# A hybrid layer: block 0's recurrent part moved into the first projection

## The chip, the cores and the metric

The kernel runs on one core of one Trainium2 chip. The metric is device microseconds from the start of the program to its end.

## What is computed

One layer on x of 1024 tokens by 1024 channels, all in float32:

```python
h = rms_norm(x, norm1_w);  proj = h @ w_in              # 3592 columns
o_sb  = rms_norm(stick_breaking_attention(sq, sk, sv))  # 8 heads of 64, blocks of 128 queries
qkv   = silu(causal_depthwise_conv(gdn_qkv, 4 taps))    # gated delta net: 4 heads of 128
o_gdn = rms_norm(gated_delta_net(l2(gq), l2(gk), gv, log_decay, write)) * silu(gdn_gate)
x = x + concat(o_sb, o_gdn) @ w_out
x = x + peer_ffn(rms_norm(x, norm2_w))   # 8 heads; 16 of 128*128 experts per head and token
```

The delta net works in chunks of 64 tokens and carries a state: within a chunk it solves a unit lower triangular system, then `v_new = u - w @ state`, `o = q_dec @ state + intra @ v_new`, `state = state * exp(g_last) + k_dec^T @ v_new`. The expert part gathers, for every token, 128 rows of `u_table` and 128 rows of `v_table`.

## The kernel before

The tokens are eight blocks of 128, and two blocks make a segment. A segment is projected, then its blocks are mixed (recurrent part, attention, output projection, queries and top-k); segment 1 is projected after block 1 is mixed. Each engine has its own program, written out in order, and the engines wait for each other's counters (semaphores). From block 1 on a table of numbers, the points, puts expert work of the block before between the steps; the first projection and block 0 have no points.

**The first projection** (`projection(0)`, one loop on each engine: SP L561, ACT L859, DVE L1212, PE L1677). `w_in` comes in 14 pairs of 256 columns, so there are 28 chunks of 128 columns (256 wide for kinds a and z) in the order of `PAIRS`. Kinds: g (queries and keys of the delta net: convolution, silu, norm), v (its values: convolution, silu, turned to token order), s (queries and keys of the attention: norm), a (its values), z (the gate: silu). Pass n of the loop is a pipeline: PE multiplies chunk n; ACT copies it out (L864 or L869); DVE convolves it; ACT and DVE do the silu of chunk n - 1 (ACT L879 to L883, DVE L1234) and n - 2 (ACT L888, DVE L1240); PE sums the squares of chunk n - 4 for its norm (the norm matmul); ACT takes ln and exp of them for chunk n - 5 (L905, L907); DVE finishes the norm of chunk n - 6 (L1249 to L1264) or copies it (L1266) and counts `normed`; PE turns a v chunk n - 7 and ACT copies it (L914). PSUM banks: `mm_bank` has two for chunks (tensor zz), `ss_bank` three for norm matmuls, so PE waits for `normed` up to chunk m - 3 before the norm matmul of chunk m = n - 4:

```python
if c >= 3:
    pe.wait_ge(normed, NCH * g + m - 2)
pe.wait_ge(squared, NORMS * g + c + 1)
```

SP stores every chunk to scratch in DRAM. Once the g and v chunks are stored it loads block 0's tiles back from there (`gdn_loads(0)`: ab_in, gkT, gqT, gv).

**The recurrent part** (the first half of `mixing(b)`: ACT L958 to L993, DVE L1285 to L1353, PE L1736 to L1791). Its pieces end at the names start 0 to 2, level 0 to 4 and state 0 and 1: sums of the log decays, diagonals, a spread of them with ones (128x512), the pair products of keys and queries, the decay (DVE's t_dt, ACT's exp, L967), five levels of the triangular solve (PE, ACT copy L978, PE, DVE L1335 and L1337), u and w, two state steps, and the copy out to hn_t (L991).

**Behind it in block 0.** ACT issues the loads of `w_out` (its own queue) in slices of 512 KB: five after L993, one in the attention, the last two after the attention's products. PE turns the two tables of sub keys (`sub_in`, into va) in the attention and ahead of the output projection, and ACT copies them (`sub_copy`, L929). SP loads the gate, the attention's q, k and v tiles, then the query weights `w_q` (8 MB in one load, L657, into the space the first projection used), waits for them, and issues seven of fourteen copies of `w_in` to a packed scratch `d_w` (`w_save`, L554); then x for block 0 (L635), the store of h (L637), the loads of block 1, and the other seven copies. The first gather of expert rows (POOL L735) waits for block 0's top-k. Segments 1 to 3 take their weights from `d_w`.

## Time and profile before

| | us |
|---|---|
| median of 3 runs (lowest, highest) | 3424.34 (3419.84, 3424.97) |
| the profiled execution | 3428.76 |
| its span, first to last instruction | 3426.8 |
| busy in the span: PE, DVE, ACT, POOL | 2366.0, 2307.4, 905.0, 2281.4 |
| moved by DMA, mean | 1258.29 MB, 367 GB/s |

Times in rows are microseconds of the profiled execution from the span's start. An instruction group has its engine, line, operation and what it writes and reads; in brackets the idle time ahead of it and who ended that. Matmuls are pipelined, so their rows overlap by a tail. The granted clock is 1.00 at TensorE's 2.4 GHz and 0.50 at 1.2 GHz.

### The profile page before, as it was taken

What the parts mean: (1) busy time and instruction counts of PE and PEld (TensorE: products, weight loads), DVE (VectorE), ACT (ScalarE), POOL (GpSimd) and SP (SyncE); (2) the same over time, 40 slices, a digit from 0 to 9 for tenths busy, and PEclk for the clock granted to TensorE, in tenths of its full rate; (3) what the DMA queues carried; (4) which work ended last, traced back from release to release, by engine and by line L of the source; (5) the groups of instructions that cost most, each with busy time, mean ns of one, the idle gap of its engine ahead of it and who ended that gap; (6) DMA issues with size and microseconds to landing.
All of it is one profiled execution on the core that took longest, in us unless ns stands there. A gap on an engine that the chain in (4) does not pass through costs nothing.

```text
span 3426.8 us, 44703 instructions
## 1 busy us (share of the span) xinstructions
PE 2366.0 (69%) x15137; PEld 1299.2 (38%) x15137; DVE 2307.4 (67%) x5581; ACT 905.0 (26%) x2550; POOL 2281.4 (67%) x2091
## 2 busy tenths in 40 slices
PE   7777646976847767768668867668757863344477
PEld 6556523654324345444244345444224420000011
DVE  3538888777787777767877777768786676444400
ACT  3423212332213223323124222324123311111122
POOL 1003875666767777776777777677777777777675
PEclk9989767988968879879778879879868875555555
DMA  5466898999999999999999999999999999999999
GB/s 158 135 237 203 305 348 309 397 381 377 354 336 395 408 388 413 409 407 404 394 366 400 408 392 413 408 406 407 407 363 401 408 398 352 400 409 409 409 402 370
DMA packets 401554, 1258.29 MB, mean 367 GB/s; under 512 B 43629, under 2 KB 107186, under 8 KB 394930
## 3 DMA queue, kind: packets, MB, share of 16 engines
q0 software_dynamic: 294912, 1073.87, 80.8%
q1 hardware_dynamic: 87986, 139.62, 11.4%
q10 hardware_dynamic: 18432, 41.95, 3.3%
q8 instruction: 123, 2.02, 0.2%
q14 instruction: 101, 0.83, 0.1%
HBM read 1232.18 MB, written 37.78 MB: 371 GB/s over the span
## 4 chain that ended last, share of the span: by engine, by line
POOL 24%; DMA 21%; PE 20%; DVE 20%; issue 9%; ACT 3%; DVEq 2%; ACTq 1%; SPq 0%; POOLq 0%
POOL u_ring L735 12%; PE zz L1616 12%; POOL v_ring L752 11%; DMA v_ring<-in_peer_v,idxT 9%; DMA u_ring<-in_peer_u,idx 8%; DVE u_ring L1170 6%; PE va L1616 3%; DMA u_ring<-in_peer_v,idxT 2%; PE rr L1616 2%; PE ox L1616 2%; POOL u_ring L752 1%; PE rr L1620 1%; DVE work L1503 1%; DVE work L1227 1%; DVE work L1446 1%
## 5 line engine op out<-in xcount | busy, mean ns | idle before, releaser
L735 POOL DMA_INDIRECT u_ring<-in_peer_u,idx x1024 | 1176.9, 1149 | 723.8 <-DVE work L1510 283.9
L752 POOL DMA_INDIRECT v_ring<-in_peer_v,idxT x960 | 1035.5, 1079 | 377.5 <-issue 235.7
L1170 DVE SCALAR_TENSOR_TENSOR u_ring<-u_ring,hn_t 128x1024 f32<-128x1024 f32 x896 | 1066.1, 1222 | 195.0 <-DMA u_ring<-in_peer_u,idx 190.8
L1616 PE MATMUL va<-v_ring,column 128*32 128x256 f32 x7680 | 769.4, 503 | 604.0 <-DMA v_ring<-in_peer_v,idxT 547.5
L1616 PE MATMUL zz<-work 128*128 128x256 f32 (+3 forms) x2880 | 649.6, 385 | 54.3 <-DVE work L1347 17.6
L1616 PEld LDWEIGHTS va<-v_ring,column 128*32 128x32 f32 x7680 | 196.9, 125 | 1143.1 <-DMA v_ring<-in_peer_v,idxT 902.0
L1616 PEld LDWEIGHTS zz<-work 128*128 128x128 f32 (+1 forms) x2880 | 477.6, 206 | 249.0 <-issue 139.6
L815 ACT ACTIVATE column<-onehot,wT 128x32 f32<-128x32 f32 x1024 | 284.8, 315 | 785.3 <-PE va L1616 749.6
L1170 DVE SCALAR_TENSOR_TENSOR u_ring<-u_ring,zz 128x1024 f32<-128x1024 f32 x128 | 156.2, 1221 | 170.0 <-DMA u_ring<-in_peer_u,idx 170.0
L1616 PE MATMUL rr<-work,later 128*128 128x512 f32 x144 | 97.3, 786 | 49.6 <-DVE work L1366 34.3
L1572 DVE TENSOR_TENSOR y_buf<-va,y_buf 128x1024 f32<-128x1024 f32 x8 | 9.8, 1220 | 171.8 <-PE va L1616 171.8
L1616 PE MATMUL zz<-w_q_t,work 128*128 128x512 f32 x224 | 112.1, 649 | 0.0
L1616 PE MATMUL rr<-w_q_t,work 128*128 128x512 f32 x224 | 106.2, 618 | 0.0
L1616 PE MATMUL ox<-work 128*128 128x64 f32 (+1 forms) x704 | 100.4, 299 | 5.6 <-ACT work L1013 5.6
L1616 PEld LDWEIGHTS ox<-work 128*128 128x128 f32 x704 | 93.0, 211 | 25.2 <-issue 25.0
L1363 DVE SCALAR_TENSOR_TENSOR work<-zz,work 128x512 f32<-128x512 f32 x72 | 49.4, 686 | 48.7 <-ACT work L1005 48.6
L1616 PE MATMUL va<-u_ring,column 128*32 128x256 f32 x512 | 63.5, 595 | 22.5 <-DMA u_ring<-in_peer_v,idxT 17.2
L1616 PE MATMUL rr<-work 128*128 128x128 f32 x512 | 73.0, 291 | 7.4 <-DVE work L1337 5.0
L1170 DVE DVE_READ_ACCUMULATOR u_ring<-u_ring,hn_t 128x1 f32 x896 | 73.6, 82 | 0.0
L752 POOL DMA_INDIRECT u_ring<-in_peer_v,idxT x64 | 60.0, 937 | 19.5 <-issue 17.1
L1616 PEld LDWEIGHTS rr<-work 128*128 128x128 f32 x512 | 66.7, 205 | 13.6 <-DVE work L1337 6.3
L1013 ACT ACTIVATE work<-work 128x512 f32<-128x512 f32 x72 | 45.0, 629 | 90.6 <-DVE work L1381 60.7
(314 smaller groups left out, 2745.5 us busy)
## 6 DMA issues: line engine op xcount, KB each, us to landing
work<-d_w SPq DMA_DIRECT2D x42, 1024.0 KB, 9.1
work<-in_w_out ACTq DMA_DIRECT2D x64, 512.0 KB, 9.7
u_ring<-in_peer_u,idx POOLq DMA_INDIRECT x1024, 11.8
v_ring<-in_peer_v,idxT POOLq DMA_INDIRECT x960
d_w<-in_w_in SPq DMA_DIRECT2D x14, 1024.0 KB, 12.9
work<-d_kT SPq DMA_DIRECT2D x36, 256.0 KB
work<-d_v SPq DMA_DIRECT2D x36, 256.0 KB, 6.7
w_q_t<-in_peer_w_q SPq DMA_DIRECT2D x1, 8192.0 KB, 25.6
```

Of the source, the lines that this page charges most:

```text
L735: g.indirect_dma_start(u_ring[:, n % RU, :], None, u_rows, bass.IndirectOffsetOnAxis(idx[b % 2][:, s:s + 1], 0)).then_inc(u_landed[n % RU] ...
L752: g.indirect_dma_start(v_row(n), None, v_rows, bass.IndirectOffsetOnAxis(idxT[b % 3][:, t:t + 1], 0)).then_inc(v_landed[slot] if slot < RV ...
L815: a.activation(column[:, m % RC, :], onehot[:, 31 - g:63 - g], ACT.Copy, scale=wT[b % 2][:, 32 * k + g:32 * k + g + 1]).then_inc(column_do ...
L1013: a.activation(att_u[hg], att_u[hg], ACT.Exp).then_inc(w_done, 1)
L1170: v.scalar_tensor_tensor(u_ring[:, m % RU, :], u_ring[:, m % RU, :], 1.0, token, ALU.mult, ALU.mult, accum_out=dots[:, s:s + 1]).then_inc( ...
L1227: last = v.scalar_tensor_tensor(areas[g].s_ring[n % 7], areas[g].cb[c % 2][:, k:k + ST], vecs[:, w[k]:w[k] + 1], areas[g].s_ring[n % 7], A ...
L1363: sp = v.scalar_tensor_tensor(att_sp[hg], bank(zz, hg), 0.0, att_l[hg], ALU.max, ALU.add)
L1446: v.max_index(top_i[:, h, c, 8:16], top_v[:, h, c, 8:16], sc[:, h, c, :])
L1503: v.tensor_reduce(e[:, of], hot[half], AX.X, ALU.add)
L1572: v.tensor_tensor(y_buf[:, :], va[:, :], y_buf[:, :], ALU.add).then_inc(y_done, 1)
L1616: return t_.matmul(out_, lhsT, rhs, start=start, stop=stop, skip_group_check=True)
L1620: last = t_.transpose(dst[:, c * P:(c + 1) * P], src[:, c * P:(c + 1) * P], ident[:, :])
```

## The change

The first projection gets an order of its own, `FIRST_PAIRS`, with the g and v chunks in the first 16 places; the other segments keep `PAIRS`. The counts that were functions of one order become methods of a class `Chunks`, and `ORDERS[g]` is the order of segment g. In segment 0 the first block's half of each g and v chunk is written straight into the tiles of the recurrent part (gqT, gkT, gv), and its decay and write columns into ab_in; only the second block's half is stored, and `gdn_loads(0)` is gone. The recurrent part becomes a generator, `recurrent(b)`, that yields at its names. For block 0 every engine calls it for one piece at the end of each pass from n = 22 (`RECUR0`) on; for other blocks `mixing(b)` runs it through as before. Since the recurrent part holds zz and rr, chunks from n = 22 go to one bank of va, and the norm matmuls of s chunks to two banks in turn (va and ox), with the wait for `normed` one further on. The sub keys are turned and copied in passes 5 and 6. `w_q` lands in eight loads of 1 MB: two during pass 26, three after the last chunk's matmuls and stores were issued, three behind the gate's load. All fourteen copies of `w_in` are issued after block 0's h, seven ahead of the loads of block 1 and seven behind them. Wait counts follow from this.

The core of the diff (q_load, k_load, v_load and gate_load are the lines of `attention_loads` and `key_loads`, each in a function):

```diff
+FIRST_PAIRS = [("v", 0), ("g", 0), ("a", 0), ("v", 1), ("g", 1), ("a", 1), ("g", 2), ("g", 3), ("s", 0), ("s", 1), ("s", 2),
+               ("s", 3), ("z", 0), ("z", 1)]
+NCH = 2 * NP
...
+ORDERS = [Chunks(FIRST_PAIRS)] + [Chunks(PAIRS)] * (NSEG - 1)
...
+FIRST_VA = 22
+RECUR0 = 22
...
-        mm_bank = [bank(zz, 0)[:, 0:ST], bank(zz, 1)[:, 0:ST]]
-        ss_bank = [bank(rr, 0)[:, 0:ST], bank(rr, 1)[:, 0:ST], bank(ox, 0)[:, 0:ST]]
+        def mm_bank(g, n):
+            return bank(va, 0)[:, 0:ST] if g == 0 and n >= FIRST_VA else bank(zz, n % 2)[:, 0:ST]
+
+        def ss_bank(g, c):
+            if g == 0 and c >= 2 * GH:
+                return (bank(va, 1) if c % 2 == 0 else bank(ox, 0))[:, 0:ST]
+            return (bank(rr, 0), bank(rr, 1), bank(ox, 0))[c % 3][:, 0:ST]
...
+                    if g == 0 and n == o.norm_end + 6:
+                        stored_to(o.norm_end)
+                        q_load(0)
+                        k_load(0, 0)
+                        v_load(0, 0)
...
+                        if kind == "g" and g == 0:
+                            sp.dma_start((d_gqT, d_gkT)[c // 4][1, :, c % 4, :],
+                                         areas[g].o_ring[m % 4][:, P:ST]).then_inc(o_stored[m % 4], 16)
...
+                    if g == 0 and n == o.z0 + 2:
+                        for k in range(6, KC):
+                            q_weights(k)
...
-                        gdn_loads(0)
...
+            def q_weights(k):
+                sp.dma_start(w_q_sb[:, k, :], peer_w_q[0][P * k:P * k + P, :]).then_inc(wq_landed, 16)
...
+            sp.wait_ge(projected, NCH)
+            for k in range(3):
+                q_weights(k)
...
-            attention_loads(0)
-            sp.wait_ge(projected, NCH)
-            sp.dma_start(w_q_sb, peer_w_q[0].rearrange("(k p) n -> p k n", p=P)).then_inc(wq_landed, 16)
-            sp.wait_ge(wq_landed, 16)
-            for j in range(NP // 2):
-                w_save(j)
+            for n in range(2):
+                sp.wait_ge(tok_stored[n], 16 * (TOKS // 2))
+            sp.wait_ge(ab_stored, 16)
+            gate_load(0)
+            for k in range(3, 6):
+                q_weights(k)
...
+                    if b == 0:
+                        for j in range(NP // 2):
+                            w_save(j)
...
+                        if g == 0:
+                            a.activation(heads(gv, GH)[:, o.ch[m][1], :], tr_bank[:, 0:P], ACT.Copy)
+                            a.activation(areas[g].tok_ring[t % 2][:, P:ST], tr_bank[:, P:ST], ACT.Copy).then_inc(turned_copied, 1)
...
+                    if g == 0 and n in (5, 6):
+                        sub_copy(n - 5)
+                    if g == 0 and n >= RECUR0:
+                        next(first, None)
...
-                act.wait_ge(gdn_landed, 64 * (b + 1))
+                if b:
+                    act.wait_ge(gdn_landed, 64 * b)
...
+                if b:
+                    for name, k in recurrent(b):
+                        at(name, k)
...
+                        if kind == "g" and g == 0:
+                            kept = heads((gqT, gkT)[ck // 4], GH)[:, ck % 4, :]
+                            v.scalar_tensor_tensor(kept, areas[g].s_ring[m % 7][:, 0:P], scale, t0[:, 0:P], ALU.mult, ALU.mult)
+                            v.scalar_tensor_tensor(areas[g].o_ring[m % 4][:, P:ST], areas[g].s_ring[m % 7][:, P:ST], scale, t0[:, P:ST],
+                                                   ALU.mult, ALU.mult).then_inc(normed, 1)
...
+                    if g == 0 and n >= RECUR0:
+                        next(first, None)
...
+                        if g == 0 and n >= FIRST_VA:
+                            pe.wait_ge(fold_copied, 2)
+                            pe.wait_ge(evacuated, n)
...
+                        if g == 0 and c >= 2 * GH:
+                            pe.wait_ge(fold_copied, 2)
+                            pe.wait_ge(normed, m - 1)
+                        elif c >= 3:
                             pe.wait_ge(normed, NCH * g + m - 2)
...
+                    if g == 0 and n in (5, 6):
+                        pe.wait_ge(vecs_ready, 2)
+                        pe.wait_ge(sub_landed, 32)
+                        if n == 6:
+                            pe.wait_ge(fold_copied, 1)
+                        turn(va[:, :], sub_in[n - 5], PH).then_inc(fold_turned, 1)
+                    if g == 0 and n >= RECUR0:
+                        next(first, None)
...
+            def recurrent(b):
                 weights_read()
                 pe.wait_ge(g_split, b + 1)
+                if b == 0:
+                    pe.wait_ge(ab_sum, 1)
+                    pe.wait_ge(turned_copied, TOKS)
...
-                    pe.wait_ge(wq_landed, 16)
+                    pe.wait_ge(wq_landed, 16 * KC)
```

On PE, where the projection ends and the recurrent part of block 0 begins (names: w_q_t holds the projection's tiles, work the recurrent part's; mean is the norm matmul of s chunks, ones x 512 the spread), before:

```order
L1616 MATMUL zz<-v_ring,w_q_t 128x256 x16
L1616 MATMUL ox<-ab_in,upto 128x4
L1616 MATMUL ox<-sm,ones 128x8
L1616 MATMUL zz<-work,ones 128x512 x2
L1620 MATMUL ox<-ident,work 128x128 x4
L1616 MATMUL rr<-work 128x128 x8
L1620 MATMUL ox<-ident,work 128x128 x4
L1616 MATMUL zz<-work 128x128 x8
```

On PE after, from the chunk of pass 24 to the level of pass 26:

```order
L1698 MATMUL va<-w_q_t 128x256 x8
L1698 MATMUL va<-w_q_t,mean 128x256
L1702 MATMUL ox<-ident,work 128x128 x4
L1698 MATMUL va<-w_q_t 128x256 x8
L1698 MATMUL ox<-w_q_t,mean 128x256
L1698 MATMUL zz<-work 128x128 x8
L1698 MATMUL rr<-work 128x128 x4
L1698 MATMUL va<-v_ring,w_q_t 128x256 x8
L1698 MATMUL va<-w_q_t,mean 128x256
L1698 MATMUL zz<-work 128x128 x8
```

Each chunk and each norm matmul now stands between two pieces of the recurrent part.

On ACT after, pass 24 and the start of pass 25 (L915 is the copy out of a chunk, L949 the square, L956 and L958 ln and exp of the norm, L1019 the exp of the decay, L930 to L934 the silu of a z chunk):

```order
L915 ACTIVATE w_q_t<-va 128x256
L949 ACTIVATE w_q_t<-w_q_t 128x256
L956 ACTIVATE w_q_t<-ox 128x256
L958 ACTIVATE w_q_t<-w_q_t 128x256
L1019 ACTIVATE work<-work 128x512
L1025 ACTIVATE work<-work,ab_in 128x128 x4
L1025 ACTIVATE work<-work,sm 128x128 x8
L1027 ACTIVATE work<-ox 128x512
L915 ACTIVATE w_q_t<-va 128x256
L930 ACTIVATE w_q_t<-w_q_t 128x256
L932 ACTIVATE w_q_t<-w_q_t 128x256
L934 ACTIVATE w_q_t<-w_q_t 128x256
```

The decay's exp, which before had no projection work ahead of it, now stands behind the copy out of chunk 24 and three passes of norms.

On SP's queue, before, from the last stores of the first projection to block 0's h:

```order
L579 DMA d_gate<-w_q_t 128x256 x4
L626 DMA work<-d_gate 128x512
L629 DMA work<-d_qT 128x512
L613 DMA work<-d_kT 128x512
L616 DMA work<-d_v 128x512
L657 DMA w_q_t<-in_peer_w_q 128x8x2048
L554 DMA d_w<-in_w_in 1024x1x256 x7
L635 DMA work<-in_x 128x1024
L637 DMA d_h<-work 128x1024
```

and after:

```order
L645 DMA work<-d_qT 128x512
L639 DMA work<-d_kT 128x512
L642 DMA work<-d_v 128x512
L616 DMA d_gate<-w_q_t 128x256 x3
L636 DMA w_q_t<-in_peer_w_q 128x2048 x3
L648 DMA work<-d_gate 128x512
L636 DMA w_q_t<-in_peer_w_q 128x2048 x3
L679 DMA work<-in_x 128x1024
L681 DMA d_h<-work 128x1024
L569 DMA d_w<-in_w_in 1024x1x256 x7
```

The tiles of the attention are loaded earlier in the queue, six of the eight query weight loads stand where the one load stood, around the gate's, and x and h go ahead of the copies.

## Rows read from the trace of the kernel before

**Rows 1.** Windows: span, busy time PE, PEld, DVE, ACT, POOL, granted clock, DMA share, GB/s.

```profile
140.00:158.50 18.50, 7.33 (x34) 6.09 (x33) 9.95 (x27) 9.13 (x24) 0.00 (x0) 0.81 0.31 97
158.50:175.00 16.50, 7.84 (x32) 5.24 (x32) 9.71 (x21) 6.14 (x17) 0.00 (x0) 0.71 0.89 334
...
209.40:320.60 111.20, 85.30 (x577) 69.90 (x577) 65.90 (x274) 35.85 (x75) 8.66 (x9) 0.92 0.54 182
...
592.00:3426.00 2834.00, 1967.94 (x13010) 989.90 (x13008) 1915.47 (x4487) 733.36 (x2135) 2067.86 (x1891) 0.76 1.01 394
```

**Rows 2.** The chain that ended last, 158 to 233: start, duration, engine, tile, line.

```profile
158.55 0.16 DVE sm L1286
...
162.09 3.52 PE zz L1616 x4
...
173.23 1.13 PE ox L1620 x4
...
196.31 0.70 DVE work L1337
...
208.77 0.60 ACT hn_t L991
...
231.39 1.71 PE va L1620 x8
```

**Rows 3.** Timeline of PE, 80 to 193: start, duration, line, operation [idle before <-releaser].

```profile
80.28 0.41 PE L1620 MATMUL ox<-ident,w_q_t 128*128 128x128 f32 x2 [1.66 <-ACT w_q_t L914]
...
97.56 0.70 PE L1616 MATMUL ox<-w_q_t,ones 128*128 128x256 f32 x2 [2.62 <-DVE w_q_t L1264]
...
118.59 3.62 PE L1616 MATMUL zz<-w_q_t 128*128 128x256 f32 x16
124.08 1.12 PE L1616 MATMUL rr<-w_q_t,ones 128*128 128x256 f32 x2 [1.88 <-DVE w_q_t L1264]
...
165.87 1.95 PE L1616 MATMUL rr<-work 128*128 128x128 f32 x16
...
175.13 2.05 PE L1616 MATMUL zz<-work 128*128 128x128 f32 x8 [0.78 <-DVE work L1323]
...
181.43 1.45 PE L1616 MATMUL zz<-work 128*128 128x128 f32 x8
...
185.60 1.13 PE L1616 MATMUL zz<-work 128*128 128x128 f32 x8
...
189.45 1.13 PE L1616 MATMUL zz<-work 128*128 128x128 f32 x8
```

**Rows 4.** Timeline of ACT, a z chunk near the projection's end.

```profile
140.02 0.38 ACT L864 ACTIVATE w_q_t<-zz 128x256 f32<-128x256 f32 x1 [4.04 <-PE zz L1616]
...
141.46 0.42 ACT L883 ACTIVATE w_q_t<-w_q_t 128x256 f32<-128x256 f32 x1
```

**Rows 5.** Timeline of DVE, the same z chunk, and the sum that makes h.

```profile
141.91 0.43 DVE L1234 SCALAR_TENSOR_TENSOR w_q_t<-w_q_t 128x256 f32<-128x256 f32 x1 [8.35 <-ACT w_q_t L883]
...
143.93 0.43 DVE L1264 SCALAR_TENSOR_TENSOR w_q_t<-w_q_t 128x256 f32<-128x256 f32 x1
...
247.18 1.22 DVE L1411 TENSOR_TENSOR work<-zz,work 128x1024 f32<-128x1024 f32 x1 [15.00 <-PE zz L1616]
```

**Rows 6.** Windows of 1 us, columns as in Rows 1: the granted clock.

```profile
124.00:125.00 1.00, 0.92 (x3) 0.74 (x4) 0.62 (x3) 0.69 (x2) 0.00 (x0) 0.62 0.04 11
172.00:173.00 1.00, 0.00 (x0) 0.00 (x0) 0.93 (x2) 0.00 (x0) 0.00 (x0) 0.51 0.94 393
```

**Rows 7.** DMA queues, 210 to 222: packets, MB, share. q10 is ACT's, q1 SP's.

```profile
q10 hardware_dynamic: 797, 2.94, 64.1%
q1 hardware_dynamic: 1007, 1.38, 33.2%
```

**Rows 8.** DMA queues, 165 to 186, while the query weights land.

```profile
q1 hardware_dynamic: 1055, 8.32, 95.7%
```

**Rows 9.** Timeline of SP's queue: the first seven copies of w_in.

```profile
187.65 16.55 SPq L554 DMA_DIRECT2D d_w<-in_w_in  x7
```

More of the change, by code:

```diff
@@ L44 @@
 NP = len(PAIRS)
-CH = [(kind, 2 * c + j) for kind, c in PAIRS for j in range(2)]
-NCH = len(CH)
+FIRST_PAIRS = [("v", 0), ("g", 0), ("a", 0), ("v", 1), ("g", 1), ("a", 1), ("g", 2), ("g", 3), ("s", 0), ("s", 1), ("s", 2),
+               ("s", 3), ("z", 0), ("z", 1)]
+NCH = 2 * NP
 PW = 2
@@ L126, in token_turn_pending @@
 def token_turn_pending(n):
-    return any(0 <= m < NCH and needs_tokens(m) for m in (n - 7, n - 8))
+    return any(0 <= m < NCH and ORDERS[1].needs_tokens(m) for m in (n - 7, n - 8))
 SHARES = {"start": ((6, 6, 6), (7.2, 6, 6)),
@@ L899, in projection @@
                     m = n - 5
-                    if 0 <= m < NCH and CH[m][0] in "gs":
-                        c = norm_count(m) - 1
+                    if 0 <= m < NCH and o.ch[m][0] in "gs":
+                        c = o.norms(m) - 1
                         act.wait_ge(summed, NORMS * g + c + 1)
@@ L1096, in mixing @@
                 at("top", 4)
+            first = recurrent(0)
             x_squares(0)
@@ L1325, in mixing @@
                 level(1)
[L1326 removed]
+                yield "start", 2
                 for lv in range(1, 6):
@@ L1337, in mixing @@
                     v.tensor_tensor(t_TT, t_TT, bank(rr, 0), ALU.subtract).then_inc(tt_ready, 1)
-                    at("level", lv - 1)
+                    yield "level", lv - 1
                 dve.wait_ge(uw_copied, b + 1)
-                if b % SEG == 0:
+                if b and b % SEG == 0:
                     for n in range(2):
@@ L1354, in mixing, with at, midway @@
                     last.then_inc(state_ready, 1)
-                    at("state", c)
+                    yield "state", c
+            def mixing(b):
+                t0 = steps_before(b)
+                mix = hn_t[b % 2][:, :]
+                def at(name, k):
+                    if b:
+                        point(name, b, k)
+                def midway(share):
+                    if b:
+                        between(share)
+                g_next = segment_before(b + 1) if b + 1 < NB else None
+                if b:
+                    for name, k in recurrent(b):
+                        at(name, k)
                 for j in range(b + 1):
@@ L1577, in _ @@
             vectors()
-            projection(0)
             v.memset(g_sel, 0.0)
             dve.drain()
+            first = recurrent(0)
+            projection(0)
             for b in range(NB):
@@ L1771, in mixing @@
                 weights_read()
+                if b == 0:
+                    pe.wait_ge(normed, ORDERS[0].norm_end)
                 pe.wait_ge(uw_copied, b + 1)
@@ L1791, in mixing, with at, midway @@
                 pe.wait_ge(og_copied, b + 1)
+            def mixing(b):
+                t0 = steps_before(b)
+                def at(name, k):
+                    fold_to(FOLD_PLAN.get((name, b, k), 0))
+                    if b:
+                        point(name, b, k)
+                def midway(share):
+                    if b:
+                        between(share)
+                if b:
+                    for name, k in recurrent(b):
+                        at(name, k)
                 def scores(j):
@@ L1913, in _ @@
             x_turns(0)
+            first = recurrent(0)
             projection(0)
```

307 lines of the change are left out of this document (154 added, 153 removed).

## The prediction

> **What bounds the kernel now.** I read the windows by stage first [rows 1]. From 592 us to the end the DMA engines are full (share 1.01, 394 GB/s): expert rows are being gathered, and no stage ahead of that is as full. That long stage is started by data, not by the clock, so I carry a microsecond gained or lost ahead of it through to the end unchanged. Ahead of it, I looked for what the change touches: the chain of waits [rows 2] enters block 0's recurrent part at 158.55 (DVE L1286) and leaves it at 208.77 + 0.60 = 209.4 (ACT L991). I call that last moment G. These 50.8 us are a ping-pong of PE, DVE and ACT in which no engine is full: in the first 16.5 us PE is busy 7.84 and DVE 9.71 [rows 1]. In the tail of the first projection just before, PE is busy only 7.33 of 18.5 us. So there is idle time to put the one into the other; the question is whether the order of waits lets it be used.
>
> **The change part by part.** The sum is the new G against 209.4, and then what shifts behind G. I count in steps, pass n of the projection's loop, and in the order of after each engine does its projection work of step n first and then its piece of the recurrent part.
>
> *Chunks 0 to 21.* Chunk 22 starts at 118.59 before [rows 3]. In after the same 22 chunks run ahead of it in another order. Added on PE: two turns of the sub keys, 8 transposes each. The row of one at half clock is 1.71 [rows 2], so 0.88 at full, 1.76 for both. Removed: two of twelve norm matmuls at 0.43, 0.86. Waits for norms: four in before, between 1.64 and 2.62 (the largest is in [rows 3]), 7.8 in all; after the first chunks hold fewer norms, and I leave one of 2.4, by that same row, and 0.2 of small ones. Waits for a copied token chunk: one of 1.66 before [rows 3]; two in after, and longer, since the second chunk of a v pair now has g chunks just ahead of it: ACT's copy out, three silu passes, an exponent and two norm passes at a pitch of 0.48 ((141.46 - 140.02)/3, [rows 4]), then the token copy in two halves, 0.6: 7 x 0.48 + 0.6 = 3.95 each. Sum: 1.76 - 0.86 + (2.6 + 7.9) - (7.8 + 1.66) = +1.9. Chunk 22 starts at about 120.5.
>
> *Steps 22 to 27, where chunk and recurrent piece alternate.* A chunk is about 3.5 us in a stream (3.62 with its tail, [rows 3]).
> Step 22: chunk 3.5, norm matmul 0.43, the two small sums 0.8: 4.7.
> Step 23: 3.5 + 0.43, a wait of 0.7 for DVE's diagonals, the spread (3.52 at half clock [rows 2], 1.75 at full), the turn and the pair products 2.2: 8.6.
> Step 24: the decay. Before, 7.6 us lie between the spread's end, 165.61, and the turn at 173.23 [rows 2]. About 2.0 of them hide behind chunk 24. The other 5.6 begin with an exponent that ACT may only do after it has copied chunk 24 out and done three passes more, 1.85 after the chunk's end. So 3.5 + 1.85 + 5.6 + 0.6 for the turn = 11.6, and PE stands idle some 7 us of it.
> Step 25 is the first with a z chunk behind it, and here every engine waits in turn. The chunk, 3.5; ACT's copy and three passes until DVE can start, 141.91 - 140.02 = 1.89; DVE's silu argument and the norm of a chunk six back, 143.93 + 0.43 - 141.91 = 2.45 [rows 4, 5]. PE's norm matmul now waits for exactly that norm (the wait is normed at m - 1 where it was m - 2, since two banks serve instead of three), 0.44. Then one level of the solve, 189.45 - 185.60 = 3.85 [rows 3], with nothing of the next chunk inside it, since PE takes the next chunk after the level. Sum 12.1. Steps 26 and 27 have the silu product besides, one more DVE pass like the one at 141.91, 0.43: 12.5 each.
> So steps 22 to 27 take 4.7 + 8.6 + 11.6 + 12.1 + 25.0 = 62.0.
>
> *Behind step 27.* Two levels, 7.7, and 1.15 since DVE has the last two norms between them; from the end of the last level (196.31 + 0.70) to G it is 12.4 [rows 2]. Together 21.2. New G at full clock: 120.5 + 62.0 + 21.2 = 203.7, against 209.4: 5.7 us gained out of 50.8. The rest goes to the z chunks, which no longer run as a tail of 18.5 us but one after another with the levels.
>
> *TensorE's clock.* The granted clock is at half, 0.51, from 172 on [rows 6], PE having been idle since 165.87 + 1.95 = 167.8, and the first level then takes 181.43 - 175.13 = 6.3 in place of 3.85 [rows 3]. A gap of 1.88 ahead of 124.08 saw a fall too, to 0.62, one of 2.62 none [rows 3, 6]. In after PE idles 7 us in step 24 and about 4.4 us in each of steps 25 to 27, between chunk and norm matmul. I take a fall in step 24 as certain; it costs half of chunk 25's first 3 us or so and of the turn, 2.2. For the three gaps behind it I bound the cost from 0 to 2.45 + 0.44 = 2.9 each, and take 1.9, as the gaps are shorter than the 5.4 of before: 5.7. The two 3.95 gaps of chunks 8 and 14: from 0 to 1.7 each; I take 0, since of the shorter gaps before only one fell. New G: 203.7 + 7.9 = 211.6, that is +2.2.
>
> The Trainium skill speaks against the change here ("TensorE: Matmul & The Clock Gate", HAM oscillation): a loop whose every pass makes TensorE wait long enough pays for its clock at every pass, not once. By that rule the three gaps cost their upper bound, 3.0 more than I take; the rows of before have no loop of this kind.
>
> *Behind G.* The query weights: before, one 8 MB load with its whole time covered. Now two pieces go during step 26 and six after the last z chunk's copy, which DVE does behind its last state update, so at about G + 1. They share the DMA engines with w_out. Between 210 and 222 the two queues moved 797 packets with 2.94 MB (w_out) and 1007 with 1.38 MB (copies) [rows 7]: they share by packet. A query weight packet is 7.9 KB (1055 packets with 8.32 MB in 21 us, so about 0.4 MB per us, [rows 8]), a w_out packet 3.7 KB, so w_out gets a third, some 0.13 MB per us. Its last two slices (1 MB), issued about 16 us behind G, then land near G + 28, and the seventh matmul of the output projection wants them near G + 26: a wait of 2. If bytes were shared evenly it would be 0. The gate's load sits behind three pieces and lands near G + 16, about when it is wanted: 0 to 1. The weights themselves are wanted at G + 42 and are there by G + 28. The sub key turn of 1.71 that stood ahead of the output projection goes; only 0.5 of it was not beside ACT's copies. Sum +1.5, bounds -0.5 and +3.
>
> The Trainium skill has the same rule ("DMA: Bandwidth & Descriptors", Queues, rings and completion order): an engine takes turns between queues packet by packet. By packet the sum has +2 for w_out, by bytes 0; the row decides for packets.
>
> *Free.* x is wanted where DVE adds it to the output projection, and there DVE waits for PE alone, 15.00 us [rows 5]; that x now goes ahead of the copies gains nothing. The four loads of the recurrent tiles go; they had landed before DVE came to 158.55. Halved stores keep their count. The copies of w_in (16.55 us of issue for seven, [rows 9]) now all follow h of block 0; the loads of block 1 queue behind seven of them, but are wanted only at the end of the ranking, 111.2 behind G [rows 1]. Cover gone, it would cost up to 16.6.
>
> Total: +2.2 + 1.5 = +3.7. The profiled execution took 3428.76 with a span of 3426.8 and 4.4 over the median of the runs, 3424.34; I put the difference on the median: 3428.0.
>
> **Rivals.**
> *Side by side.* If the projection's chain hides behind the recurrent part, the six chunks add only their PE time, 6 x 3.93 = 23.6, to the recurrent part at full clock, 50.8 less 1.77 (spread), 2.45 (first level) and 0.5 (turn) = 46.1. New G 120.5 + 69.7 = 190.2, -19.2, with what is behind G -17.7: 3406.6; halfway 3417. For it: the busy shares of the windows. Against it: three engines that work in order, and the copy out of chunk n that stands ahead of ACT's recurrent piece.
> *The clock falls in every gap.* Place: steps 25 to 27 and the two token gaps. Price: -5.7 + 2.2 + 3 x 2.9 + 2 x 1.7 + 1.5 = +10.1: 3434.4, and up to +16 if chunks 26 and 27 start at half clock too (1.7 each, and 2.3 for a longer stay). It decides for slower by 0.2% once two of the three gaps and one token gap pay in full. For it: the falls at 172 and 124. Against it: the gaps of 1.66 and 2.62 without one [rows 3].
> *The copies collide* with block 1's loads and the first gathers: up to +16.6, 3441. Against: 111.2 us of cover.
> *The change doesn't do it.* The order of after has the recurrent rows between the chunks; no chance worth a number.
>
> **How the numbers follow.** Forecast 0.48 (3420 to 3433), side by side 0.22, clock in every gap 0.24, copies 0.06. Runs of this kernel can tell a difference from about 0.2%, 6.8 us. Faster by that: 0.20 of the second case and 0.03 of the forecast, 0.23. Slower: 0.20 of the third, 0.05 of the fourth, 0.05 of the forecast, 0.30. Same: 0.47. The range leaves out half of the side by side case and the top of the copies: 3411 to 3440.
>
> **What would show it.** In the profile after: chunk 22 starting near 120; the three z chunks about 12 to 15 us apart, each followed on PE by an idle stretch of 4 us, released by DVE's norm; the clock at 0.5 after those stretches; ACT L991's counterpart ending between 204 and 215; w_out's late wait in the output projection; the first gather as far behind G as before. It is wrong if the z chunks come every 8 us, if PE's wait is for something else than the norm, or if the gathers start earlier and the end doesn't follow.

## The result and the profile after

The changed kernel takes 3438.79 us (median of 7 runs, 3434.34 to 3448.76), the kernel before 3424.34 beside it (7 runs): ratio 1.005, 95% interval 1.0035 to 1.0065. It is slower by half a per cent, 12 to 22 us by the interval. The forecast was 3428.0, no change to be measured, and that missed; the time lies inside the range, close to its upper end, and in the case of the rival "the clock falls in every gap".

The profiled execution took 3437.58 with a span of 3435.6, against 3428.76 and 3426.8: +8.8. Most of the text is about these; that the medians differ by 14.45 is taken up under *Open*, at the end of "Why the prediction missed".

First the windows by stage, columns as in [rows 1]: chunks 22 to 24 with their recurrent pieces, the three z steps, what follows up to G (the end of ACT's copy into hn_t, now 213.18), from G to the start of block 1's ranking work, and the rest.

```profile
116.40:141.90 25.50, 17.45 (x86) 14.37 (x87) 14.20 (x32) 10.84 (x31) 0.00 (x0) 0.89 0.06 19
141.90:192.00 50.10, 33.78 (x128) 29.14 (x127) 12.47 (x25) 13.03 (x32) 0.00 (x0) 0.67 0.14 50
192.00:213.20 21.20, 15.53 (x114) 13.64 (x112) 12.30 (x30) 3.18 (x6) 0.00 (x0) 0.94 0.21 64
213.20:330.30 117.10, 86.63 (x561) 69.24 (x561) 65.97 (x275) 33.92 (x73) 8.66 (x9) 0.86 0.80 285
...
600.00:3435.00 2835.00, 1934.63 (x12998) 987.02 (x12990) 1911.87 (x4485) 731.02 (x2126) 2070.61 (x1891) 0.78 1.01 393
```

The z steps stand out: 50.1 us in which DVE and ACT are busy for a quarter and the granted clock averages 0.67. From G on, what took 111.20 us before takes 117.10. The last stage, full of DMA, is as it was.

The timeline of PE shows the pattern of a z step; it answers to [rows 3].

```profile
141.00 1.11 PE L1702 MATMUL ox<-ident,work 128*128 128x128 f32 x4 [7.17 <-DVE work L1384]
141.91 5.92 PE L1698 MATMUL va<-w_q_t 128*128 128x256 f32 x16
152.36 1.19 PE L1698 MATMUL ox<-w_q_t,mean 128*128 128x256 f32 x2 [4.53 <-issue]
153.34 1.92 PE L1698 MATMUL zz<-work 128*128 128x128 f32 x8
155.95 2.08 PE L1698 MATMUL zz<-work 128*128 128x128 f32 x8 [0.69 <-ACT work L1031]
157.81 1.92 PE L1698 MATMUL rr<-work 128*128 128x128 f32 x8
159.52 3.97 PE L1698 MATMUL va<-v_ring,w_q_t 128*128 128x256 f32 x16
168.35 1.19 PE L1698 MATMUL va<-w_q_t,mean 128*128 128x256 f32 x2 [4.87 <-issue]
...
175.51 4.50 PE L1698 MATMUL va<-v_ring,w_q_t 128*128 128x256 f32 x16
184.88 1.19 PE L1698 MATMUL ox<-w_q_t,mean 128*128 128x256 f32 x2 [4.87 <-issue]
```

Chunk 25 is done at 147.8, then PE stands idle 4.53 us ahead of a norm matmul of 0.6, which takes 1.19 because the clock has gone to half; the level's three groups take 1.92, 2.08 and 1.92 instead of the 1.05, 1.16 and 1.06 that they take at full clock (as in the kernel with PE kept busy, below). The trace names no releaser for the idle time. The timelines of ACT and of DVE do. ACT:

```profile
147.87 0.38 ACT L915 ACTIVATE w_q_t<-va 128x256 f32<-128x256 f32 x1 [5.12 <-PE va L1698]
...
149.30 0.42 ACT L934 ACTIVATE w_q_t<-w_q_t 128x256 f32<-128x256 f32 x1
```

And DVE in the same step:

```profile
149.75 0.43 DVE L1301 SCALAR_TENSOR_TENSOR w_q_t<-w_q_t 128x256 f32<-128x256 f32 x1 [8.20 <-ACT w_q_t L934]
...
151.77 0.48 DVE L1336 SCALAR_TENSOR_TENSOR w_q_t<-w_q_t,vecs 128x256 f32<-128x256 f32 x1
152.18 0.69 DVE L1387 TENSOR_TENSOR work<-work,levels 128x512 f32<-128x512 f32 x1
```

ACT copies the chunk out and does three passes, DVE the silu argument and a norm that ends at 152.25, and PE starts 0.1 later. These are the waits of the prediction, one for one; what they cost in clock is another matter.

Behind G, the chain of waits, which answers to [rows 2]:

```profile
213.41 3.99 DMA d_gate<-w_q_t
...
217.59 14.55 DMA work<-d_gate
...
232.16 0.70 DVE hn_t L1474
...
239.68 16.92 PE zz L1698 x32
```

The gate's load is now a link of the chain. The timeline of SP's queue shows what it is queued behind (answers to [rows 9]):

```profile
213.87 1.80 SPq L636 DMA_DIRECT2D w_q_t<-in_peer_w_q  x3
217.59 0.33 SPq L648 DMA_DIRECT2D work<-d_gate  x1
217.97 1.37 SPq L636 DMA_DIRECT2D w_q_t<-in_peer_w_q  x3
219.38 0.43 SPq L679 DMA_DIRECT2D work<-in_x  x1
```

256 KB take 14.55 us behind 3 MB, while `w_out` lands beside them. And the output projection takes 16.92 where it took 14.2; windows of 2 us from its start, columns as in [rows 6]:

```profile
240.00:242.00 2.00, 2.00 (x3) 0.85 (x3) 0.00 (x0) 0.00 (x0) 0.00 (x0) 0.50 0.99 408
...
244.00:246.00 2.00, 2.00 (x4) 0.87 (x3) 0.00 (x0) 0.00 (x0) 0.00 (x0) 0.61 0.00 0
246.00:248.00 2.00, 2.00 (x6) 0.93 (x5) 0.00 (x0) 0.00 (x0) 0.00 (x0) 1.00 0.00 0
```

PE never waits in there; it does three matmuls in 2 us at half clock and six at full. So the 9.5 us by which the projection's end, and with it h, comes later (256.62 against 247.11) fall into G +3.81, the gate +3.25 (from G to the turn of mix 23.30, before 20.05) and the slow start of the projection +2.45 (from that turn to its end 20.14, before 17.69). Block 1's ranking work starts 9.7 later, and the span is 8.8 longer: what comes late there stays late.

### The profile page after: what moved, and what is told of

Same layout as the page of the kernel before. It is cut to its first block, busy times and chain, and to the rows that moved or that the text cites. A ratio compares the mean times of both kernels' runs of the same rounds, so it can differ in the third digit from the quotient of the medians.

```text
span 3435.6 us, 44718 instructions
## 1 busy us (share of the span) xinstructions
PE 2346.3 (68%) x15137; PEld 1307.0 (38%) x15137; DVE 2306.7 (67%) x5590; ACT 905.0 (26%) x2554; POOL 2283.5 (66%) x2091
## 4 chain that ended last, share of the span: by engine, by line
DMA 23%; PE 21%; DVE 21%; POOL 20%; issue 8%; ACT 3%; DVEq 2%; ACTq 1%; SPq 0%; POOLq 0%
DMA v_ring<-in_peer_v,idxT 12%; PE zz L1698 12%; POOL u_ring L785 10%; POOL v_ring L802 9%; DMA u_ring<-in_peer_u,idx 8%; DVE u_ring L1231 8%; PE va L1698 4%; PE rr L1698 2%; PE ox L1698 2%; DMA u_ring<-in_peer_v,idxT 1%; PE rr L1702 1%; DVE work L1584 1%; DMA work<-d_w 1%; DVE work L1294 1%; DVE work L1462 1%
## 5 line engine op out<-in xcount | busy, mean ns | idle before, releaser
L802 POOL DMA_INDIRECT v_ring<-in_peer_v,idxT x960 | 1048.7, 1092 | 373.5 <-issue 237.2
L1698 PE MATMUL va<-v_ring,column 128*32 128x256 f32 x7680 | 752.6, 493 | 615.1 <-DMA v_ring<-in_peer_v,idxT 559.0
L1698 PE MATMUL va<-u_ring,column 128*32 128x256 f32 x512 | 50.7, 484 | 33.7 <-DMA u_ring<-in_peer_v,idxT 29.0
## 6 DMA issues: line engine op xcount, KB each, us to landing
work<-in_w_out ACTq DMA_DIRECT2D x64, 512.0 KB, 10.1
d_w<-in_w_in SPq DMA_DIRECT2D x14, 1024.0 KB, 12.5
```

Of the source, the lines that this page charges most:

```text
L802: g.indirect_dma_start(v_row(n), None, v_rows, bass.IndirectOffsetOnAxis(idxT[b % 3][:, t:t + 1], 0)).then_inc(v_landed[slot] if slot < RV ...
L1698: return t_.matmul(out_, lhsT, rhs, start=start, stop=stop, skip_group_check=True)
```

## The experiments

One table first, since the start varies: the start of chunk 22 on PE, G, the time between (which the interleaving sets), the start of block 1's ranking work (the first product into u_ring on DVE), and the ratio to the kernel before, each from its own profile and its own runs. "Gate first" and the other names are explained below.

| kernel | chunk 22 | G | between | block 1 | ratio (95%) |
|---|---|---|---|---|---|
| before | 118.59 | 209.37 | 90.8 | 320.62 | 1 |
| changed | 116.42 | 213.18 | 96.8 | 330.30 | 1.0050 (1.0035 to 1.0065) |
| gate first | 116.35 | 210.91 | 94.6 | 323.77 | 1.0030 (1.0018 to 1.0042) |
| no interleaving, two norm banks | 122.40 | 224.20 | 101.8 | 336.75 | 1.0039 (1.0023 to 1.0054) |
| no interleaving, three norm banks | 122.10 | 213.31 | 91.2 | 326.25 | 1.0017 (1.0003 to 1.0031) |
| PE kept busy | 122.01 | 205.72 | 83.7 | 322.37 | 1.0010 (0.9997 to 1.0023) |
| third norm bank | 121.98 | 203.64 | 81.7 | 319.64 | 0.9996 (0.9980 to 1.0011) |
| loosened order | 119.36 | 192.82 | 73.5 | 309.91 | 0.9984 (0.9975 to 0.9993) |
| copies ahead of x | 122.26 | 216.81 | 94.6 | 347.37 | 1.0070 (1.0048 to 1.0092) |
| all together | 121.82 | 191.06 | 69.2 | 303.16 | 0.9954 (0.9939 to 0.9970) |
| and token gaps | 119.25 | 188.48 | 69.2 | 300.51 | 0.9943 (0.9929 to 0.9956) |

From block 1's start to the end of the span it is 3106.2 us before and 3105.3 to 3109.8 in the others of the table, so what is gained or lost ahead of it is kept within some 4 us, as the prediction took it. The single run of "gate first and the transposes", which is not in the table, has 3101.7 there; why is open.

**Gate first.**

```diff
             sp.wait_ge(projected, NCH)
-            for k in range(3):
-                q_weights(k)
             projection_stored(0)
...
             gate_load(0)
-            for k in range(3, 6):
+            for k in range(6):
                 q_weights(k)
```

> One edit to the changed kernel: SP issues the gate's load of block 0 ahead of all six late pieces of the query weights, not behind three of them. Theory (the load shares the DMA engines with 3 MB of weights that were issued before it, 14.55 us for 256 KB): the load takes 3 to 5 us, the gate's multiply no longer starts at G + 19.0 but where the attention releases it, G + 14.3 as before, so -4.7; PE then idles about 4.5 and not 7.36 ahead of the turn of mix and the output projection takes 14.2 in place of 16.9, -2.7. Together -7.4, 3431. Rival (the multiply is late for another reason): 0. Rival (w_out's late half becomes the next wait, as 6 MB of weights lie ahead of it): between -2 and -5.

3438.27 us, ratio 1.0030. The load takes 5.6 us from issue to landing instead of 14.6. PE's idle time ahead of the turn of mix is back at 4.49 (timeline of PE):

```profile
230.61 1.97 PE L1700 MATMUL rr<-ident,hn_t 128*128 128x128 f32 x8 [4.49 <-DVE hn_t L1482]
233.81 16.24 PE L1696 MATMUL zz<-work 128*128 128x512 f32 x32 [1.23 <-ACT work L1087]
```

From G to the turn it is 19.70, 3.6 less than in the changed kernel: the gate was the wait, though 4.7 had been expected of it. The projection still takes 16.24: the shorter gap did not bring its clock back, and that part of the expectation fell. The sum, 4.3, lies where the rival had it (-2 to -5), but not by the rival's cause: PE is busy without a break, at a granted clock of 0.50, so it waits for no late half of `w_out` (a window of 2 us, columns as in [rows 1]):

```profile
236.00:238.00 2.00, 2.00 (x3) 0.69 (x3) 0.00 (x0) 0.00 (x0) 0.00 (x0) 0.50 1.07 434
```

These 4.3 us, from G to h, are the trace's; the intervals of the two ratios overlap, so the times alone don't show it.

**No interleaving, two norm banks.**

```diff
-FIRST_VA = 22
-RECUR0 = 22
+FIRST_VA = 28
+RECUR0 = 99
...
+                if g == 0:
+                    for _ in first:
+                        pass
```

> The changed kernel without the interleaving: block 0's recurrent part starts when the first projection has ended, everything else (tiles written directly, order of the pairs, eight pieces, x ahead of the copies) stays. Theory (alternating with the z chunks costs more than the overlap gives): chunk 22 at 116.4 plus 40.0 to the end of the projection's tail plus 50.8 of recurrent part, as these took before: G at 207, 6 earlier than in the changed kernel; the gate and the query weights are then loaded beside the recurrent part, so no late gate, -7.4. Together -13, 3426. Rival (the interleaving gains and the loss is only behind G): G at 220 or later, and the time not below 3436.

3441.64 us: not 13 faster but no faster at all, with G at 224.20. The theory as I put it fell, and the numbers are the rival's (G at 220 or later, not below 3436). That does not yet show that interleaving gains, for this version still has something that the interleaving brought along. What PE shows at the end of the projection, with nothing interleaved:

```profile
142.51 1.19 PE L1704 MATMUL ox<-w_q_t,mean 128*128 128x256 f32 x2 [4.53 <-issue]
...
153.11 1.19 PE L1704 MATMUL va<-w_q_t,mean 128*128 128x256 f32 x2 [4.87 <-issue]
```

The first two gaps are those of the changed kernel, to the hundredth; the third is 5.24. They come from the two norm banks (PE's norm matmul waits for the norm of the chunk just before), not from the levels between the chunks. I had left the two banks in.

**No interleaving, three norm banks.** On top of the last edit:

```diff
-            if g == 0 and c >= 2 * GH:
-                return (bank(va, 1) if c % 2 == 0 else bank(ox, 0))[:, 0:ST]
             return (bank(rr, 0), bank(rr, 1), bank(ox, 0))[c % 3][:, 0:ST]
```

> The changed kernel without the interleaving and without what it needs in PSUM: the recurrent part of block 0 runs behind the whole first projection, whose chunks use two banks and whose norms three, as before. The earlier undoing had left two norm banks, and its z chunks still stood 4.5 to 5.2 us each at the norm. Theory (the interleaving itself costs, direct tiles are worth nothing or a little): no gaps of 4.5 at the z chunks, recurrent part from about 158 as before, G at 207 to 210, output projection 16.3 since the sub key turns no longer warm the clock ahead of it (+1.8); block 1 starts 0 to 2 behind before's 320.6, time 3424 to 3429. Rival (the new order of the pairs costs too, since the keys and queries of the attention are now normed last): G at 213 or later, 3432 and more.

3432.86 us, ratio 1.0017. The gaps at the z chunks are 0.6, then the recurrent part starts (timeline of PE):

```profile
141.87 0.70 PE L1702 MATMUL ox<-w_q_t,mean 128*128 128x256 f32 x2 [0.60 <-DVE w_q_t L1337]
...
162.29 0.56 PE L1702 MATMUL ox<-ab_in,upto 128*128 128x4 f32 x2 [14.91 <-DVE sm L1354]
```

From chunk 22 to G it takes 91.2, as before (90.8); G is at 213 only because chunk 22 began 3.5 us later. The rival's numbers (G at 213 or later, 3432 and more) came true by that: if the new order of the pairs costs something, it does so ahead of chunk 22. So direct tiles and the new order of the pairs are worth nothing in this stretch, and the interleaving as it was written costs 5.6 (96.8 less 91.2).

**PE kept busy.** A repeat of a z chunk's matmuls stands in each wait:

```diff
+            def again(n, times):
+                pe.wait_ge(evacuated, n + 1)
...
                         last.then_inc(projected, 1)
+                        if g == 0 and n > 24:
+                            again(n, 1)
...
+                    if g == 0 and n == 24:
+                        again(n, 2)
```

> The changed kernel with PE kept busy in its waits: the matmuls of z chunk 24 are done again twice ahead of the wait for the decay, those of chunks 25 to 27 once ahead of the wait for the norm, into the same bank, which nobody reads any more. They add no result. Theory of the clock (falls in each gap cost half-clock norm matmuls, levels and chunk starts): chunk 25 takes 3.6 and not 5.9, each level's three groups about 3.2 and not 5.9, the steps of the z chunks 12 to 12.5 us and not 16 to 17.6; G at 200, time -13, 3426. Rival (the waits, not the clock, set the step; or the filler runs at half clock itself): steps stay at 16 or become longer, time the same or +5.

3431.65 us, ratio 1.0010: 7 us less than the changed kernel by the medians, 0.4% (some 14 us) by the ratios. Timeline of PE, the second z step:

```profile
163.46 3.72 PE L1698 MATMUL va<-v_ring,w_q_t 128*128 128x256 f32 x16 [0.47 <-ACT w_q_t L915]
167.86 0.67 PE L1698 MATMUL va<-w_q_t,mean 128*128 128x256 f32 x2 [0.67 <-issue]
168.36 1.05 PE L1698 MATMUL zz<-work 128*128 128x128 f32 x8
```

Only the clock differs, and it is full in all three steps. They take 12.3, 12.6 and 12.8 us instead of 17.6, 16.0 and 16.5; from chunk 22 to G 83.7 instead of 96.8. Nothing else was changed, so 13 us of the changed kernel's 96.8 are the clock's. Block 1 starts only 7.9 earlier than in the changed kernel's profile, since here chunk 22 began 5.6 later.

**Third norm bank.** Norm 13 goes to rr 1, which is idle during the levels, so norms 13 to 15 have three banks between them:

```diff
+            if g == 0 and c >= 13:
+                return (bank(rr, 1), bank(ox, 0), bank(va, 1))[c - 13][:, 0:ST]
...
-                            pe.wait_ge(normed, m - 1)
+                            pe.wait_ge(normed, m - 1 if c < 13 else m - 2)
```

> The changed kernel with the third norm bank (rr 1) alone, ACT and DVE still doing their projection work ahead of their piece. It tells which half of the loosened version does the work. Theory (the order of the pieces on ACT and DVE is what matters): PE goes past the norm at once, but the level's second group waits for ACT's copy behind ACT's passes and its corrections for DVE's work; a step stays at 11 to 16, G within -8 of the changed kernel's 213, time -2 to -8. Rival (the bank was the whole tie): steps of 8, as in the loosened version, time -19.

3426.37 us, ratio 0.9996: as fast as before. I had expected a gain of 2 to 8 us, steps of 11 to 16 and G within 8 of the changed kernel's. It gained 12 by the medians, G came 9.5 earlier, and the steps take 11.3, 9.5 and 10.4: between that theory and the rival (steps of 8), so the bank alone is worth more than I thought and is not the whole tie. The middle step takes 9.5 (timeline of PE):

```profile
158.78 3.62 PE L1700 MATMUL va<-v_ring,w_q_t 128*128 128x256 f32 x16
...
162.67 1.05 PE L1700 MATMUL zz<-work 128*128 128x128 f32 x8
166.38 1.16 PE L1700 MATMUL zz<-work 128*128 128x128 f32 x8 [2.66 <-ACT work L1033]
```

The wait has moved behind the level's first group, where ACT's copy of it stands behind ACT's passes; it is 2.66 instead of 4.87, and this step keeps its clock. The next one loses it behind a wait of 2.16.

**Loosened order.** The third bank, and ACT and DVE do their recurrent piece first from step 25 on:

```diff
+LEVELS0 = 25
...
                 for n in range(NCH + 9):
+                    if g == 0 and n >= LEVELS0:
+                        next(first, None)
...
-                    if g == 0 and n >= RECUR0:
+                    if g == 0 and RECUR0 <= n < LEVELS0:
                         next(first, None)
```

> The changed kernel with the strict turn of the engines loosened from step 25 on: ACT and DVE do their piece of the recurrent part ahead of their projection work of the same step, and three norm banks serve (bank rr 1, idle during the levels, is the third), so PE's norm matmul waits for the norm of the step before. Theory (each z step is the sum of chunk, ACT's passes, DVE's norm and level because the order lets none of them overlap): ACT's and DVE's work goes beside the next chunk, a step takes 3.5 + 3.85 + 0.44 = 7.8 at full clock and up to 10 with falls; three steps fall from 50 to 23 to 30, G at 187 to 194, time -19 to -26, 3413 to 3420. Rival (ACT or DVE is full in these steps): steps of 12 or more, -12 at most. Rival (the clock alone): steps of 14, -7.

3419.24 us, ratio 0.9984, 0.66% better than the changed kernel; its interval (0.9975 to 0.9993) lies below 1, so it is a little faster than the kernel before. The first z step takes 9.7, with the half clock that step 24 leaves behind; the other two take 7.55 and 8.0 (timeline of PE):

```profile
154.56 3.62 PE L1705 MATMUL va<-v_ring,w_q_t 128*128 128x256 f32 x16
158.01 0.63 PE L1705 MATMUL ox<-w_q_t,mean 128*128 128x256 f32 x2
158.48 1.05 PE L1705 MATMUL zz<-work 128*128 128x128 f32 x8
160.22 1.16 PE L1705 MATMUL zz<-work 128*128 128x128 f32 x8 [0.69 <-ACT work L1036]
```

Chunk and level follow each other with one wait of 0.69, which a level has when it runs alone; ACT's and DVE's work on the projection goes beside the next chunk. In 154.6 to 162.1 PE is busy 6.81 us of 7.50, DVE 4.07 and ACT 3.26: neither of these two was ever full, the order was what held PE.

**Copies ahead of x.** The seven copies of w_in go back to their old place, behind the query weights and ahead of x.

```diff
             for k in range(3, 6):
                 q_weights(k)
+            for j in range(NP // 2):
+                w_save(j)
```

> The changed kernel with the first seven copies of w_in back ahead of x, as before. Theory (their place is free either way): x still lands ahead of the end of the output projection, block 1's loads find an emptier queue but have 100 us of cover; 0, between -2 and +2. Rival (copies and w_out share the DMA engines): w_out's late half lands past 250 in place of 243.5 and the output projection waits, +3 to +6.

3451.36 us, ratio 1.0070: 12.6 more than the changed kernel by the medians, though the intervals of the two ratios overlap. In the traces, from G to the start of block 1, it is 130.6 us against 117.1, so 13.4 more. Neither theory had it: w_out is not late (the projection takes 16.2), but x is. SP's queue:

```profile
223.24 36.91 SPq L569 DMA_DIRECT2D d_w<-in_w_in  x7
260.19 3.69 SPq L679 DMA_DIRECT2D work<-in_x  x1
```

PE then waits 13.21 us for h (272.64, released by DVE's sum, which waited for x until 271.34). Issuing seven copies takes SP 16.55 with an empty queue [rows 9] and 36.91 behind 6 MB of weights.

**All together.** Loosened order, gate first, chunk 24 repeated twice in the wait for the decay, and eight transposes that nobody reads where the sub key turns stood:

```diff
                 turn(rr[:, :], hn_t[b % 2], KC).then_inc(mix_turned, 1)
+                if b == 0:
+                    turn(va[:, :], hn_t[0], KC)
```

> All that helped, together: the loosened order with the third norm bank, the gate's load ahead of the late query weights, chunk 24's matmuls done twice more in the wait for the decay (clock held), and eight transposes of mix that nobody reads ahead of the output projection (they stand where the sub key turns stood). If the parts add: against the loosened version -4.4 (gate, PE's idle ahead of the turn 8.84 to 4.5), -1.8 (projection from 16.1 to 14.2 less the turns' own time), -2.7 (chunk 25 and the turn at full clock): block 1 starts near 301, time about 3410. If w_out's late half becomes the wait in the output projection, 3 to 5 of it are lost: 3414.

3410.78 us, ratio 0.9954, faster than both. The parts add: block 1 starts at 303.16, and from chunk 22 to G it is 69.2.

**Gate first and the transposes.** The last edit alone, on the kernel with the gate first:

> The changed kernel with the gate's load ahead of the late query weights and eight transposes of mix, which nobody reads, ahead of the output projection, where the sub key turns stood. Against the one with the gate alone, from the start of the turn of mix to the end of the output projection: 19.4 there, 17.7 in the kernel before. Theory (the sub key turns kept PE busy and so had the clock up when the projection began): 17.7 to 18.1. Rival (w_out's late half holds the projection, not the clock): 19.4 plus the 1.7 of the turns, 21.

One run, 3433.49. Timeline of PE:

```profile
238.05 1.97 PE L1700 MATMUL rr<-ident,hn_t 128*128 128x128 f32 x8 [4.49 <-DVE hn_t L1482]
239.81 1.92 PE L1700 MATMUL va<-ident,hn_t 128*128 128x128 f32 x8
241.52 14.79 PE L1696 MATMUL zz<-work 128*128 128x512 f32 x32
```

From the turn of mix to the projection's end 18.30, against 19.48 with the gate alone and 17.69 before: work that serves nothing makes this stretch 1.2 shorter. The projection was held by the clock; w_out's late half, which has the same time to land, holds nothing. The stretch is a little longer than the 17.7 to 18.1 that I expected.

**And token gaps.** Six more pairs of matmuls in each of the two waits ahead of a token turn:

```diff
+                        if g == 0 and t % 2:
+                            again(n, 1, 6)
                         pe.wait_ge(normed, NCH * g + m + 1)
```

> The version with all that helped, and filler in the two token gaps as well: ahead of the second token turn of each v pair six of the last chunk's eight matmul pairs are done again into its bank, which ACT has copied out. The falls behind these gaps made the next chunks 1.7 to 2.8 longer each. Theory: gaps of 3.23 filled for 2.7, no fall, chunk 22 at 118 to 119 in place of 121.8, time -3, 3405 to 3408. Rival (the fill delays the turn, or ACT's copy comes late): chunk 22 at 121 to 124, 0 to +2.

3404.80 us, ratio 0.9943. Chunk 22 starts at 119.25, and no window of 5 us between 40 and 115 is under full clock. It is not told apart in time from the version without it (the intervals overlap).

**Both kernels again**, each for a second profile.

> The changed kernel as it is, for a second profile. Its first profile took 5.6 us less to chunk 22 than six of the eight variants with the same start on PE (116.4 against 121.8 to 122.6), with no fall of the clock at 28 to 35 and none behind the first token gap. Theory (that run was a lucky draw): chunk 22 near 122, G near 217, time 3439 to 3446. Rival (something in the variants makes them late): chunk 22 at 116 to 117 again.

> The kernel before, for a second profile. Theory: its start falls at 28 to 35 as in its first profile, chunk 22 at 118 to 119, G at 208 to 210. Rival (its profile was an unlucky draw as that of the changed kernel was a lucky one): chunk 22 at 116 to 117, G at 207.

The changed kernel: 3439.95, chunk 22 at 116.41 and G at 213.35, the same as the first time within 0.2. The theory of a lucky draw fell. The kernel before: 3430.07, chunk 22 at 118.55, G at 209.35. The two profiles differ again by about as much, 10.9 in the span (3438.1 and 3427.2).

## Why the prediction missed

*Chunk 22.* Predicted 120.5, measured 116.42. The two token gaps are there, 3.23 each in place of 3.95, and one norm wait of 2.19 in place of 2.4. The second gap is followed by a fall (two chunks in 8.76, +1.7), which I had set at nothing. What I could not foresee is the start: the first two chunks behind the small projection took 9.49 before and 7.15 now, with no fall of the clock there, and that is 4.2 of the difference with what led up to it. The prediction has no term for it, and other traces of the same start do fall (see *Open*): that chunk 22 came early is luck for the forecast.

*Steps 22 to 27 at full clock.* Predicted 62.0. With PE kept busy they took 62.75 (122.01 to 184.76), step by step 4.3, 9.0, 11.7, 12.3, 12.6 and 12.8 where I had 4.7, 8.6, 11.6, 12.1, 12.5 and 12.5. The sum of waits at full clock was right, and so was that the engines would not run side by side in this order of work. At the clock it got, the z chunks came 17.6 and 16.0 apart, not 12 to 15.

*The clock: the step that failed.* I took +7.9: 2.2 for step 24 and 1.9 for each of three gaps, between 0 and 2.9, "as the gaps are shorter than the 5.4 of before". In the changed kernel the six steps take 75.6 (116.42 to 192.03), 12.9 more than at full clock. Step 24's fall cost 2.7 of it (0.4 at the turn, 2.3 in chunk 25), near the 2.2. The three gaps, 4.53 to 4.87, all paid, and more than my upper bound: 17.6 - 12.3 less the 2.3 of chunk 25's slow start is 3.0, then 3.4 and 3.7, so 10.1 where I had 5.7, since the next chunk starts at half clock too (3.97 and 4.50 in place of 3.62). Choosing 1.9 by the length of the gap was the error. The price of a gap was measured in that trace, and the nearer row was 5.4, not 1.66 or 2.62.

The rule of the Trainium skill that I set against the change ("TensorE: Matmul & The Clock Gate", HAM oscillation) has it so: a loop that makes TensorE wait long enough in every pass pays in every pass. The trace agrees: three gaps, three falls.

*Behind step 27.* Predicted 21.2, measured 21.15, of which a little is still the clock's: with PE kept busy it is 20.96.

*Behind G: mis-sized as well.* Predicted +1.5, measured +5.7 (h at G + 43.4, before G + 37.7). The gate was to land at G + 16, about when it is wanted, and cost 0 to 1. DVE was ready for it at G + 14.3 (227.52) and it landed at G + 19.0, which cost 3.25: the three pieces ahead of it were seen, but the load was issued at G + 4.4, behind the landing of the gate's last store, and then took 14.55. The sub key turns were to be worth 0.5 when gone. They cost 1.2 to 1.8 when gone, because they had stood where PE would idle, and the output projection began with its clock up. The late wait for w_out, +2, did not come.

How the queues share can be read from the changed kernel, in the window 217 to 233, while the query weights and w_out land together: SP's queue moved 671 packets with 4.15 MB, ACT's 710 packets with 2.58 MB. The packets are near equal and the bytes are not, so the sharing is by packet, as the prediction took it; the row that it took this from (797 packets beside 1007, [rows 7]) showed it less well.

The Trainium skill ("DMA: Bandwidth & Descriptors", Queues, rings and completion order) has an engine take turns by packet. The trace agrees: 671 packets to 710. But w_out landed before PE came to it, so the 2 us that were put on this rule did not come.

*Free.* Block 1 did not wait for its loads, and x was there in time; both as predicted. That x ahead of the copies "gains nothing" holds against the kernel before. In the changed kernel it is needed: with the late query weights, the old place of the copies costs 13.4 us between G and block 1.

*The sum and the rivals.* On the pair of profiles: -2.2 (chunk 22), +6.0 (to G), +5.7 (behind G), 9.5, where I had +1.9, +0.3 and +1.5, so 3.7. The early chunk 22 hides 4.1 us of what the other two terms missed; without it the profile would be further off. The rival with a fall in every gap (+10.1, up to +16) is what came, though with other terms: fewer falls at the tokens, dearer gaps, and a gate that no case had at that price. "Side by side" is what the code could have been: 69.7 us from chunk 22 to G was its price, and the version with all that helped takes 69.2 (with a filler in step 24, which that sum did not have).

*Open.* The medians differ by 14.45, the spans of the two pairs of profiles by 8.8 and 10.9. In eleven traces of kernels that have the changed order of pairs (and no repeats in the token gaps), chunk 22 starts at 116.4 in three, at 119.4 in one and at 121.3 to 122.4 in seven, with the clock under full somewhere between 28 and 35 us in these eight and not in the three. It may be that the timed runs of the changed kernel often have the late start, but no trace of them shows it.

## What to carry to other kernels

When two chains are put into each other, write down for each engine what its next instruction waits for in the same pass: if PE's next matmul needs ACT and DVE to finish this pass first, the stages add up, however idle the engines are. One more bank and the other chain's piece ahead of its own work turned 16 us a step into 8. A gap on TensorE costs what comes behind it as well, so price it by the nearest gap in the same trace, and don't go by its length alone; and when work is moved away, ask whether it was keeping a clock up, and when loads move later, ask what stands behind them in the same queue.

## What the runs showed of the hardware

TensorE's clock paid for useless work: repeating whole chunks in four waits took 13 us out of a stretch of 97, and eight unread transposes shortened a stretch by 1.2 net of their own 1.7. The length of a gap did not decide alone whether the clock fell: with the third norm bank, waits of 2.35 and 2.66 left it at 1.00, and one of 2.16, in the same place a step later, was followed by 0.50. The granted clock goes between its two levels, 1.2 and 2.4 GHz, and nearly the same start of a program can fall or not: PE's first two chunks behind the small projection, in the changed kernel

```profile
28.88 7.15 PE L1698 MATMUL zz<-w_q_t,v_ring 128*128 128x256 f32 x32
```

and in the one with the gate first and the transposes, whose code up to there is the same:

```profile
29.49 9.91 PE L1696 MATMUL zz<-w_q_t,v_ring 128*128 128x256 f32 x32
```

An issuing queue can be the bottleneck itself: one of the seven copies behind the weights held SP for 17.71 us in the chain of waits, and the load behind all seven was issued 37 us late.
